# A decoder step on one core: sample scores with query and keys exchanged, constants resident from the head, prompt scores split into two rounded parts

## The chip, the cores and the metric

The kernel runs on one core of a Trainium2 chip. Its time is the device time of one execution in microseconds (us); the profile's span runs from the first to the last instruction of one profiled execution. The engines are PE (TensorE: matmuls and transposes), DVE (VectorE), ACT (ScalarE), POOL (GpSimd) and SP (which only issues DMAs here). TensorE's granted clock is either 1.2 GHz (shown as 0.50) or 2.4 GHz (1.00).

## The reference

One layer of a hybrid decoder for a prompt of 1024 tokens and for 8 samples of one token, each with 4096 cached positions. Four branches run side by side (stick-breaking attention, sparse attention, gated linear attention, cross-attention into a memory), are merged by gates, and a mixture of experts follows. The change touches the sparse attention of both groups and the start of the stick-breaking attention:

```
def nsa_attend(q, g, q_pos, kcmp, vcmp, ks_blk, vs_blk, kw, vw, kw_pos, rel_bias):
...
    ls = jnp.einsum('bqhd,bqkd->bqhk', q, ks_g).astype(jnp.float32) * scale
    ls = ls + rel_bias_lookup(rel_bias, dist_s).transpose(0, 1, 3, 2)
    p_s = masked_softmax(ls, (dist_s >= 0)[:, :, None, :])
    o_s = jnp.einsum('bqhk,bqkd->bqhd', p_s.astype(vs_g.dtype), vs_g)
```

q has 4 heads of 64; the selected, the window and the compressed keys have one head of 64 each. Everything is float32.

## The kernel before

The program is a row of blocks with a barrier between them, and in each block every engine's instructions stand in the order written by hand:

1. Projections of memory, samples and prompt (0 to 524 us). The first DMAs bring the constants that are always resident, `cst`.
2. The prompt's attention (524 to 886). First stick-breaking: 36 units (tile of 128 queries, block of 128 keys), whose scores PE forms from `QAbd`, the queries of two heads side by side in a block-diagonal buffer that POOL fills (`bdA`). Meanwhile POOL gathers pages of the samples' compressed keys and sums them (`cmp_gather`, `cmp_sum`). Then sparse attention: for each of 8 query tiles t eight jobs, four heads over the selected keys (t + 1 blocks of 128) and four over the window (at most 5 blocks). For a job PE forms the score (L1202), DVE adds the bias and takes the maximum (L1396, L1397), ACT takes the exponential (L1300), PE transposes (L1213), ACT copies (L1291), PE multiplies by the values (L1225). POOL copies a tile's queries into `QBbd` (L1096, `bdB`) and, between two tiles' copies, gathers and sums the pages that are left: two after tile 1, one after each later tile.
3. The samples' attention (886 to 1030). For each sample b, 33 x 128 selected keys lie as rows in `Ks`. `turn(b, g)` transposes four times 128 x 128 (L1592), ACT copies the result to `KT` (L1701), `score(b, g)` multiplies it (L1605), with 128 keys as the stationary operand and `qpair`, 8 columns, as the moving one, so that the scores stand with keys on partitions. DVE adds the bias in `sel_keys(b)` (L1759), and forms window and memory scores in `near_keys(b)` (L1747 to L1753). DVE's work on compressed keys and on the ranking of blocks stands between them. After sample 7 the softmax of all samples runs once, and then the values are multiplied.
4. Merge gates, and the mixture of experts (1030 to 2250).

In block 2 the constants that are not in `cst` are loaded as `late` at its start; PE waits for them (`c2_in`) before its first score, which adds the mask `causalneg`. SP then loads the lookup tables and the page table; DVE's program begins with a wait for the page table and with index work.

Of the kernel before, what the change touches and what calls it, by code (L numbers as in the profile page):

```python
# [22 lines left out]
F32 = mybir.dt.float32  # L23
# [8 lines left out]
KD = D // 128  # L32
# [45 lines left out]
def shape_constants():  # L78
# [16 lines left out]
    c["negtri"] = -1.0 * (a >= b)  # L95
    c["negones"] = -np.ones((128, 128))
    c["causal01"] = 1.0 * (a < b)
    c["causalneg"] = NEG * (a >= b)
# [76 lines left out]
def build(nc, I, O, consts_at, C_d, OH_d, RO_d, stages):  # L175
    ctx = ExitStack()
    with ctx:
# [26 lines left out]
        c_early, c_late = consts_at["negtri"][0], consts_at["onehot8"][0]  # L204
# [37 lines left out]
        arena = sb1("arena", [128, KD * NP1])  # L242
# [696 lines left out]
        acur = [late_w]  # L939

        def big(*dims, r=128):

            n = int(np.prod(dims))
            v = arena[0:r, acur[0]:acur[0] + n]
            acur[0] += n
            assert acur[0] <= KD * NP1, acur[0]
# [10 lines left out]
        keep = acur[0]  # L957
# [4 lines left out]
        kcT = big(16)  # L962
# [6 lines left out]
        after_bias = acur[0]  # L969
# [4 lines left out]
        QBbd = [big(2, 2, 128) for _ in range(2)]  # L974
        ring_at = acur[0]
# [3 lines left out]
        au = [big(512) for _ in range(2)]  # L979
        cursor[0] = 0  # L980
# [21 lines left out]
        late_ring = [arena[:, ring_at + 2048 * n:ring_at + 2048 * n + 2048] for n in range(2)]  # L1002
# [6 lines left out]
                 "kc_sq", "kc_r", "kc_n", "kc_tp", "kc_ready", "bd_zero", "bdA", "bdB", "z_done", "l_ready", "spA_ready",  # L1009
# [34 lines left out]
        def _(pool):  # L1044
# [18 lines left out]
            for b in QAbd + QBbd:  # L1063
                last = G.memset(b[:, :, :, :], 0.0)
            last.then_inc(S2["bd_zero"], 1)
            pool.wait_ge(S2["bd_zero"], 1)
            for t in range(NT):
# [3 lines left out]
                for a in range(2):  # L1071
                    for hh in range(2):
                        r = slice(64 * hh, 64 * hh + 64)
                        last = G.tensor_scalar(QAbd[t % 2][r, a, hh, :], TT[r, a, cols], 0.125, None, ALU.mult)
                last.then_inc(S2["bdA"], 1)
                first = sum(CMP_AT[0:t])
# [11 lines left out]
            for t in range(NT):  # L1088
# [4 lines left out]
                for a in range(2):  # L1093
                    for hh in range(2):
                        r = slice(64 * hh, 64 * hh + 64)
                        last = G.tensor_copy(QBbd[t % 2][r, a, hh, :], TT[r, 4 + a, cols])  # L1096
                last.then_inc(S2["bdB"], 1)
                if t:
                    pool.wait_ge(S2["bdB"], t + 1)
                    if t == 1:  # L1100
                        pool.wait_ge(S2["av_done"], len(units))
                        pool.wait_ge(S2["R_ready"], len(units))
                    for g in range(NCA + t if t > 1 else NCA, NCA + t + 1):
                        cmp_gather(g)
                        cmp_sum(g)

        @block.tensor
        def _(pe):
# [84 lines left out]
            for j in range(len(jobs) + 3):  # L1193
                if j < len(jobs):
                    t, h, kind = jobs[j]
                    k0, n = span(t, kind)
                    pe.wait_ge(S2["bdB"], t + 1)
# [38 lines left out]
                if t < NT and step == 3:  # L1236
                    if t:
                        pe.wait_ge(S2["oc2_read"], t)
                    for h in range(4):
                        last = MM(bank(7)[:, h * 16:h * 16 + 16], QBbd[t % 2][:, h // 2, h % 2, :], kcT, start=True, stop=True)  # L1240
# [74 lines left out]
        def _(dve):  # L1315
# [15 lines left out]
            def biases(u):  # L1331
# [15 lines left out]
                if u == 14:  # L1347
                    dve.wait_ge(S2["kc_tp"], 1)
                    V.tensor_copy(kcT[:, :], bank(7)[:, 128:144])
# [16 lines left out]
            dve.wait_ge(S2["c2_in"], 16)  # L1366
            for u in range(len(units) + 2):
                biases(u)
# [72 lines left out]
        acur[0] = keep  # L1441
# [40 lines left out]
        assert cursor[0] <= SMALL - 1024, cursor[0]  # L1482
# [1260 lines left out]
```

## Time and profile before

| what | value |
|---|---|
| median of 3 runs | 2251.76 us (2248.89 to 2252.11) |
| the profiled execution's own time | 2251.66 us |
| its span | 2249.7 us |
| PE busy | 1993.6 us (89%) |
| DVE, ACT, POOL busy | 844.7, 530.3, 446.1 us |
| mean granted clock | 0.910 |

The span is some 2 us shorter than the time of the execution, which also holds what lies ahead of the first and behind the last instruction. Busy shares are means over stages that differ much, so a stage has to be read for itself.

### The profile page before, as it was taken

The page shows a single profiled execution, that of the slowest core. Times are in us where ns is not written, and L with a number is a line of the kernel's source. Part 1 is how long each engine was busy: PE and PEld are TensorE (multiplying, and loading weights), DVE is VectorE, ACT ScalarE, POOL GpSimd, SP SyncE. Part 2 cuts the span into 40 slices and gives each one's busy share as a digit, 9 for nine tenths or more (in the row PEclk, how much of TensorE's full clock was granted, in tenths as well). Part 3 has the DMA queues.
Part 4 walks back from the last instruction along what each step waited for, and adds up shares of the span by engine and source line. Part 5 has one row for each costly group of instructions (what it writes and reads, how often), then busy time and mean ns, then how long its engine had stood idle before and what let it go on. Part 6 is the DMA issues. An engine that isn't in the chain of part 4 may idle for free. (4 is left out here: it accounts for less than half of the span.)

```text
span 2249.7 us, 26042 instructions
## 1 busy us (share of the span) xinstructions
PE 1993.6 (89%) x9948; PEld 1407.1 (63%) x9948; DVE 844.7 (38%) x1414; ACT 530.3 (24%) x1132; POOL 446.1 (20%) x548
## 2 busy tenths in 40 slices
PE   5899999977998997986999999999999669999991
PEld 2245555544645786975987787878644257777770
DVE  1233334332255764554666565622111321111114
ACT  1112322323465554212121212121000001111110
POOL 0000000002166520101123232311000043333313
PEclk9999999987898999558999999999999879999996
DMA  8010001002022211735455665534311069998116
GB/s 307 11 50 26 26 26 39 28 12 60 23 90 75 76 39 53 275 123 166 140 185 181 198 202 168 197 112 144 111 57 56 11 277 413 364 364 337 47 47 244
DMA packets 140981, 301.34 MB, mean 134 GB/s; under 512 B 28431, under 2 KB 92600, under 8 KB 127257
## 3 DMA queue, kind: packets, MB, share of 16 engines
q0 software_dynamic: 43840, 197.23, 23.7%
q1 hardware_dynamic: 97050, 102.85, 14.3%
q8 instruction: 63, 1.03, 0.2%
q14 instruction: 28, 0.23, 0.0%
HBM read 294.88 MB, written 36.59 MB: 147 GB/s over the span
## 5 line engine op out<-in xcount | busy, mean ns | idle before, releaser
L819 PE MATMUL PS<-arena,OT 128*128 128x492 f32 (+1 forms) x720 | 318.7, 593 | 7.5 <-ACT small L502 7.5
L2033 PE MATMUL PS<-rows_high,gate_high 128*128 128x344 f32 x768 | 263.4, 343 | 15.7 <-DVE rows_low L2155 15.7
L2034 PE MATMUL PS<-rows_low,gate_high 128*128 128x344 f32 x768 | 249.8, 325 | 0.0
L2035 PE MATMUL PS<-rows_high,gate_low 128*128 128x344 f32 x768 | 249.7, 325 | 0.0
L819 PEld LDWEIGHTS PS<-arena,OT 128*128 128x128 f32 (+1 forms) x720 | 127.5, 183 | 163.5 <-issue 150.9
L2033 PEld LDWEIGHTS PS<-rows_high,gate_high 128*128 128x128 f32 x768 | 148.7, 194 | 45.5 <-issue 38.7
L2034 PEld LDWEIGHTS PS<-rows_low,gate_high 128*128 128x128 f32 x768 | 148.4, 193 | 2.0
L2035 PEld LDWEIGHTS PS<-rows_high,gate_low 128*128 128x128 f32 x768 | 148.3, 193 | 0.0
L2289 PE MATMUL PS<-TT,small 128*128 128x512 f32 (+1 forms) x288 | 136.4, 635 | 1.5 <-PEq L193 1.5
L1974 POOL DMA_INDIRECT TT<-in_cache_sb_k,page_rows x64 | 61.4, 960 | 329.0 <-DVE TT L2126 283.7
L2039 PE MATMUL PS<-OT,small 128*128 128x344 f32 x384 | 126.5, 452 | 0.0
L2689 DVE TENSOR_TENSOR small<-small,PS 128x256 f32<-128x256 f32 x32 | 13.5, 421 | 300.5 <-ACT small L2647 300.5
L2081 ACT ACTIVATE small<-PS 128x344 f32<-128x344 f32 x96 | 43.9, 457 | 345.9 <-PE PS L2039 345.8
L2592 PE MATMUL PS<-TT,OT 128*128 128x256 f32 x512 | 118.4, 385 | 7.2 <-DMA arena_last<-in_w_eu,small 5.8
L2592 PEld LDWEIGHTS PS<-TT,OT 128*128 128x128 f32 x512 | 98.9, 194 | 34.4 <-issue 22.1
L2592 PE MATMUL PS<-arena_last,OT 128*128 128x256 f32 x512 | 115.7, 379 | 0.0
L2592 PEld LDWEIGHTS PS<-arena_last,OT 128*128 128x128 f32 x512 | 97.3, 190 | 13.2
L2289 PEld LDWEIGHTS PS<-TT,small 128*128 128x128 f32 (+1 forms) x288 | 54.3, 191 | 77.1 <-issue 77.1
L2171 DVE TENSOR_TENSOR small<-small,PS 128x344 f32<-128x344 f32 x72 | 36.7, 509 | 155.7 <-ACT small L2081 155.7
L1980 POOL DMA_INDIRECT TT<-in_cache_sb_v,page_rows x64 | 69.4, 1084 | 112.9 <-PE PS L2005 92.7
L442 POOL COPY VA<-small 128x256 f32 x8 | 3.2, 402 | 438.9 <-ACT small L502 438.9
L2039 PEld LDWEIGHTS PS<-OT,small 128*128 128x128 f32 x384 | 69.2, 188 | 19.2
(500 smaller groups left out, 3210.4 us busy)
## 6 DMA issues: line engine op xcount, KB each, us to landing
gate<-in_w_in SPq DMA_DIRECT2D x32, 512.0 KB, 5.9
slot_rows<-small SPq DMA_DIRECT2D x32, 512.0 KB, 3.2
arena<-in_w_in SPq DMA_DIRECT2D x5, 1968.0 KB, 19.1
OT<-in_x_prompt SPq DMA_DIRECT2D x8, 512.0 KB, 4.7
hT_scratch<-OT SPq DMA_DIRECT2D x8, 512.0 KB, 3.8
small<-in_w_branch SPq DMA_DIRECT2D x32, 128.0 KB, 7.5
arena_last<-in_x_prompt SPq DMA_DIRECT2D x8, 512.0 KB
normed_rows<-arena_last SPq DMA_DIRECT2D x8, 512.0 KB, 2.6
```

The costliest lines, as they stand in the source:

```text
L819: last = MM(bank(PBANK[c])[0:R, 0:CH], hTs[:, j, 0:R], W1[:, j, c * CH:(c + 1) * CH], start=(j == 0), stop=(j == KD - 1))
L1974: G.indirect_dma_start(kring[g % 3], None, sbk, bass.IndirectOffsetOnAxis(ap=idx_all.bitcast(U32)[:, 9 * (g // 8) + g % 8:9 * (g // 8) + g ...
L1980: G.indirect_dma_start(vring[g % 3], None, sbv, bass.IndirectOffsetOnAxis(ap=idx_all.bitcast(U32)[:, 9 * (g // 8) + g % 8:9 * (g // 8) + g ...
L2033: MM(G, H[:, k, :], hTh[:, k, cols], start=(k == 0), stop=False)
L2034: MM(G, H[:, k, :], hTl[:, k, cols], start=False, stop=False)
L2035: MM(G, L[:, k, :], hTh[:, k, cols], start=False, stop=(k == KD - 1))
L2039: last = MM(U, wbr[w % 2][:, a, :], OT[:, 2 * n + a, cols], start=(a == 0), stop=(a == 1))
L2081: A(sgm[u % 2], bank(u % 3)[:, 0:TC], ACT.Sigmoid).then_inc(sg_ready, 1)
L2171: V.tensor_tensor(mtmp, sgm[u % 2], U, ALU.mult).then_inc(mtmp_ready, 1)
L2289: last = MM(bank(2 * (t % 2) + half)[0:R, :], mT[:, k, C_(t)], wout[:, k, half * 512:half * 512 + 512], start=(k == 0), stop=(k == KD - 1))
L2592: last = MM(bank(n % 2)[:, m * DE:m * DE + DE], rowsT[n % 2][:, k, :], w[n][:, k, :], start=(k == 0), stop=(k == KD - 1))
L2689: V.tensor_tensor(hid[par], sil5[par], bank(par)[:, DE:2 * DE], ALU.mult).then_inc(S5["hid_ready"], 1)
```

## The change

Three things are done.

First, the masks `negtri` and `causalneg` move into the resident constants, which are loaded at the head of the program; PE waits for the rest only at its fifth step (x = 4) and DVE at its eighth. POOL clears only the off-diagonal halves of `QAbd`, and of the second buffer after the first one's queries are written; two heads' queries are written by one instruction.

Second, the prompt's sparse scores use the rounded format (`F32R`). `q_split` holds, for a head, the rounded query on its own 64 partitions and the rest (query less rounded query) on the other 64; `k_high` and `k_low` hold the rounded keys and the rest on all 128 partitions, twice the same 64 rows. Two matmuls, with `k_high` and with `k_low`, are summed. POOL makes all four parts, tile by tile, in place of its copies. The compressed keys are split in the same way by DVE. The buffers of stick-breaking attention are closed and their space is used for `k_high` and `k_low`, so the first keys wait for stick-breaking's last use of them.

Third, the samples' scores are formed the other way round: `qpair` is stationary, the 512 keys of a group stream, and the scores stand as 8 rows. ACT copies them into `score_rows` at partition 32 (b mod 4), and once four samples are in, `columns` transposes them back, group by group. `sel_keys(quad)` adds the bias for four samples at once, from two alternating banks.

```diff
-        c_early, c_late = consts_at["negtri"][0], consts_at["onehot8"][0]
+        c_early, c_late = consts_at["negones"][0], consts_at["onehot8"][0]
...
-            for b in QAbd + QBbd:
-                last = G.memset(b[:, :, :, :], 0.0)
-            last.then_inc(S2["bd_zero"], 1)
-            pool.wait_ge(S2["bd_zero"], 1)
+            def off_diagonal(b):
+                G.memset(b[64:128, :, 0, :], 0.0)
+                return G.memset(b[0:64, :, 1, :], 0.0)
+
+            off_diagonal(QAbd[0]).then_inc(S2["bd_zero"], 1)
...
-                for a in range(2):
-                    for hh in range(2):
-                        r = slice(64 * hh, 64 * hh + 64)
-                        last = G.tensor_copy(QBbd[t % 2][r, a, hh, :], TT[r, 4 + a, cols])
-                last.then_inc(S2["bdB"], 1)
+                halves = [slice(64 * hh, 64 * hh + 64) for hh in range(2)]
+                for hh, r in enumerate(halves):
+                    G.tensor_copy(q_split[t % 2][r, :, hh, :], TT[r, 4:6, cols]).then_inc(S2["q_high"], 1)
+                pool.wait_ge(S2["q_high"], 2 * (t + 1))
+                for hh, r in enumerate(halves):
+                    G.tensor_tensor(q_split[t % 2][halves[1 - hh], :, hh, :], TT[r, 4:6, cols], f32v(q_split[t % 2][r, :, hh, :]),
+                                    ALU.subtract).then_inc(S2["bdB"], 1)
+                    pool.wait_ge(S2["bdB"], 3 * t + hh + 1)
+                if t == 0:
+                    pool.wait_ge(S2["av_done"], len(units))
+                    pool.wait_ge(S2["R_ready"], len(units))
+                G.tensor_copy(k_high[:, :, cols], TT[:, 6:8, cols]).then_inc(S2["k_high"], 1)
+                pool.wait_ge(S2["k_high"], t + 1)
+                G.tensor_tensor(k_low[:, :, cols], TT[:, 6:8, cols], f32v(k_high[:, :, cols]), ALU.subtract).then_inc(S2["bdB"], 1)
+                pool.wait_ge(S2["bdB"], 3 * (t + 1))
...
-            pe.wait_ge(S2["c2_in"], 16)
+            pe.wait_ge(S2["bd_zero"], 1)
             for x in range(len(units) + 3):
                 u = x - 1
+                if x == 4:
+                    pe.wait_ge(S2["c2_in"], 16)
...
-                        last = MM(bank(2 * (j % 2), 2)[:, c:c + w], QBbd[t % 2][:, h // 2, h % 2, :],
-                                  TT[:, 6 + kind, k0 * 128 + c:k0 * 128 + c + w], start=True, stop=True)
+                        for part, ks in enumerate((k_high, k_low)):
+                            last = MM(bank(2 * (j % 2), 2)[:, c:c + w], q_split[t % 2][:, h // 2, h % 2, :],
+                                      ks[:, kind, k0 * 128 + c:k0 * 128 + c + w], start=(part == 0), stop=(part == 1))
...
-                if g == 0 and b >= 2:
-                    pe.wait_ge(S3["sel_used"], b - 1)
+                if i >= 2:
+                    pe.wait_ge(S3["row_evac"], i - 1)
+                to = bank(7 * (i % 2))[32 * (b % 4):32 * (b % 4) + 8, :]
                 if g < NKT - 1:
-                    for n in range(4):
-                        c = 8 * (4 * g + n)
-                        MM(bank(7 * (b % 2))[:, c:c + 8], KT[i % 4][:, n * 128:n * 128 + 128], qpair[:, b, :, :].rearrange("p a b -> p (a b)"),
-                                  start=True, stop=True)
+                    last = MM(to, qpair[:, b, :, :].rearrange("p a b -> p (a b)"), KT[i % 4][:, :], start=True, stop=True)
...
+            def columns(b, g):
+                at = NKT * (b // 4) + g
+                pe.wait_ge(S3["row_evac"], b * NKT + g + 1)
+                if at >= 2:
+                    pe.wait_ge(S3["sel_used"], at - 1)
+                for n in range(4 if g < NKT - 1 else 1):
+                    last = TR(bank(5 + at % 2)[:, 128 * n:128 * n + 128], score_rows[g][:, 128 * n:128 * n + 128], ident)
+                last.then_inc(S3["row_tp"], 1)
...
+            def rows(b, g):
+                i = b * NKT + g
+                act.wait_ge(S3["row_scored"], i + 1)
+                if b >= 4:
+                    act.wait_ge(S3["row_tp"], g + 1)
+                r, w = (slice(32 * (b % 4), 32 * (b % 4) + 8), 512) if g < NKT - 1 else (slice(32 * (b % 4), 32 * (b % 4) + 4), 128)
+                A(score_rows[g][r, :], bank(7 * (i % 2))[r, 0:w], ACT.Copy).then_inc(S3["row_evac"], 1)
...
-            def sel_keys(b):
-                dve.wait_ge(S3["sel_scored"], b + 1)
-                V.tensor_tensor(SC4[:, b, :, 0:NSEL], bank(7 * (b % 2))[:, 0:4 * NSEL].rearrange("p (r h) -> p h r", h=4),
-                                bsel.rearrange("p r h -> p h r"), ALU.add).then_inc(S3["sel_used"], 1)
+            def sel_keys(quad):
+                for g in range(NKT):
+                    at = NKT * quad + g
+                    dve.wait_ge(S3["row_tp"], at + 1)
```

Here is how the instructions stand on POOL where sparse attention begins: before, the copies for tiles 0 and 1, then the first of the gathers with its sums.

```order
L1096 COPY arena<-TT 64x128 x8
L1050 DMA arena<-in_cache_nsa_cmp_k,page_rows 128x2048
L1059 TENSOR_TENSOR arena<-arena 128x1024
L1059 TENSOR_TENSOR arena<-arena 128x512
L1059 TENSOR_TENSOR arena<-arena 128x256
```

And now, at the same place on POOL:

```order
L1114 CAST q_split0<-TT 64x2x128 x2
L1117 TENSOR_TENSOR q_split0<-TT,q_split0 64x2x128 x2
L1123 CAST k_high<-TT 128x2x128
L1125 TENSOR_TENSOR k_low<-TT,k_high 128x2x128
L1114 CAST q_split1<-TT 64x2x128 x2
L1117 TENSOR_TENSOR q_split1<-TT,q_split1 64x2x128 x2
L1123 CAST k_high<-TT 128x2x128
L1125 TENSOR_TENSOR k_low<-TT,k_high 128x2x128
L1065 DMA last_pages<-in_cache_nsa_cmp_k,page_rows 128x2048
```

Four copies of a tile have become six operations, and all of them stand ahead of the same gather; each later tile has the six between two gathers too.

On PE, sample 3 before, whose groups are transposes (L1592) and products of 8 columns (L1605):

```order
L1592 MATMUL PS<-cst,arena 128x128 x8
L1605 MATMUL PS<-small,VA 128x8 x4
L1592 MATMUL PS<-cst,arena 128x128 x4
L1605 MATMUL PS<-small,VA 128x8 x4
L1592 MATMUL PS<-cst,arena 128x128 x4
L1605 MATMUL PS<-small,VA 128x8 x4
L1594 MATMUL PS<-cst,arena 64x128
L1605 MATMUL PS<-small,VA 128x8 x4
L1608 MATMUL PS<-small,VA 128x4
```

And now sample 3 on PE, the last of a quad, with the transposes back (L1650) of VSt, VWt, KWt and small, which hold the rows of four samples:

```order
L1627 MATMUL PS<-cst,sample_pages 128x128 x8
L1639 MATMUL PS<-VA,small 8x512
L1627 MATMUL PS<-cst,sample_pages 128x128 x4
L1639 MATMUL PS<-VA,small 8x512
L1650 MATMUL PS<-cst,VSt 128x128 x4
L1627 MATMUL PS<-cst,sample_pages 128x128 x4
L1639 MATMUL PS<-VA,small 8x512
L1650 MATMUL PS<-cst,VWt 128x128 x4
L1629 MATMUL PS<-cst,sample_pages 64x128
L1639 MATMUL PS<-VA,small 8x512
L1650 MATMUL PS<-cst,KWt 128x128 x4
```

Four products have become one; samples 3 and 7 have 17 transposes more, samples 0 to 2 and 4 to 6 have none of these.

On DVE, around the same sample, the additions of the bias (`sel_keys`) stood one to a sample, here for sample 3, behind the three steps on compressed scores and ahead of the window and memory scores of sample 4:

```order
L1786 TENSOR_TENSOR small<-PS,arena 4x512
L1787 TENSOR_REDUCE small<-small 4x8
L1788 TENSOR_TENSOR small<-small 4x512
L1759 TENSOR_TENSOR TT<-PS,arena 128x4x33
L1747 TENSOR_TENSOR small<-TT 128x320 x4
```

And now on DVE at that place:

```order
L1856 TENSOR_TENSOR small<-PS,kept 4x512
L1857 TENSOR_REDUCE small<-small 4x8
L1858 TENSOR_TENSOR small<-small 4x512
L1823 TENSOR_TENSOR TT<-PS,kept 128x4x8 x16
L1827 TENSOR_TENSOR TT<-PS,kept 128x4 x4
L1806 TENSOR_TENSOR small<-TT 128x320 x4
```

Twenty additions for samples 0 to 3 stand where the one for sample 3 stood; those of samples 0 to 2 are gone from their places, and the other twenty stand behind the window scores of sample 7.

## Rows read from the trace of the kernel before

**Rows 1.** Windows: length, busy us by engine (instructions), granted clock, DMA share, GB/s

```profile
768.90:886.00 117.10, 113.21 (x767) 91.65 (x766) 77.41 (x124) 61.23 (x113) 23.45 (x33) 1.00 0.08 28
893.00:900.00 7.00, 0.19 (x2) 0.00 (x1) 2.36 (x4) 0.56 (x3) 0.58 (x1) 0.74 1.01 411
900.00:951.00 51.00, 49.87 (x262) 48.22 (x263) 25.28 (x44) 12.15 (x24) 7.29 (x8) 0.50 0.76 266
951.00:997.00 46.00, 45.77 (x216) 42.95 (x214) 28.41 (x56) 10.64 (x20) 3.96 (x5) 0.50 0.48 163
```

**Rows 2.** Timeline, head of the prompt's attention: start, us, instruction [idle before <-releaser]

```profile
529.42 2.07 PE L1160 MATMUL PS<-arena,TT 128*128 128x256 f32 x4 [7.45 <-DMA arena<-in_shape_table]
...
536.20 0.17 DVE L1319 TENSOR_SCALAR small<-small 128x8 f32<-128x8 int32 x1 [15.39 <-DMA small<-in_page_table]
```

**Rows 3.** Timeline of PE in sparse attention: tiles 0, 2 and 4 begin

```profile
706.01 1.19 PE L1202 MATMUL PS<-TT,arena 128*128 128x128 f32 x4 [6.35 <-POOL arena L1096]
...
731.34 0.91 PE L1202 MATMUL PS<-TT,arena 128*128 128x384 f32 x2 [0.71 <-POOL arena L1096]
...
761.60 1.02 PE L1202 MATMUL PS<-TT,arena 128*128 128x512 f32 x2
762.47 0.60 PE L1213 MATMUL PS<-cst,small 128*128 128x128 f32 x4
...
768.90 1.35 PE L1202 MATMUL PS<-TT,arena 128*128 128x512 f32 x4
```

**Rows 4.** Timeline of POOL in sparse attention

```profile
704.59 2.63 POOL L1096 COPY arena<-TT 64x128 f32<-64x128 f32 x8
707.49 0.99 POOL L1050 DMA_INDIRECT arena<-in_cache_nsa_cmp_k,page_rows  x1 [0.27 <-POOL arena L1096]
...
730.01 1.28 POOL L1096 COPY arena<-TT 64x128 f32<-64x128 f32 x4
...
738.15 5.28 POOL L1059 TENSOR_TENSOR arena<-arena 128x1024 f32<-128x1024 f32 x4 [5.60 <-DMA arena<-in_cache_nsa_cmp_k,page_rows]
743.51 0.32 POOL L1059 TENSOR_TENSOR small<-arena 128x64 f32<-128x64 f32 x1
```

**Rows 5.** Windows near the program's start, columns as in rows 1

```profile
44.00:50.00 6.00, 5.59 (x9) 1.16 (x10) 0.62 (x2) 0.39 (x1) 0.00 (x0) 0.50 0.91 244
56.00:80.00 24.00, 24.00 (x59) 5.22 (x58) 0.00 (x0) 1.71 (x3) 0.00 (x0) 1.00 0.05 22
```

**Rows 6.** Timeline of PE, the rounded format, in the merge gates

```profile
1052.42 0.32 PE L2034 MATMUL PS<-rows_low,gate_high 128*128 128x344 f32 x1
1052.58 0.32 PE L2035 MATMUL PS<-rows_high,gate_low 128*128 128x344 f32 x1
```

**Rows 7.** Groups of POOL by shape: busy us, mean ns, idle before

```profile
L1059 POOL TENSOR_TENSOR small<-small 128x256 f32<-128x256 f32 x8 | 7.3, 916 | 0.6
L1059 POOL TENSOR_TENSOR arena<-arena 128x256 f32<-128x256 f32 x8 | 5.9, 737 | 0.6
...
L442 POOL COPY VA<-small 128x256 f32 x8 | 3.2, 402 | 438.9 <-ACT small L502 438.9
```

**Rows 8.** Timeline of PE, a group of sample 4

```profile
954.24 1.09 PE L1592 MATMUL PS<-cst,arena 128*128 128x128 f32 x4
955.12 1.71 PE L1605 MATMUL PS<-small,VA 128*128 128x8 f32 x8
```

**Rows 9.** Timeline of ACT, a row of 512 on 4 partitions

```profile
948.97 0.61 ACT L1723 ACTIVATE small<-small 4x512 f32<-4x512 f32 x1
```

**Rows 10.** Timeline of DVE: small additions from PSUM, and the samples' end

```profile
834.86 0.25 DVE L1424 TENSOR_TENSOR small<-PS,arena 128x64 f32<-128x64 f32 x1
...
996.81 0.38 DVE L1759 TENSOR_TENSOR TT<-PS,arena 128x132 f32<-128x132 f32 x1 [5.41 <-PE PS L1608]
...
998.48 1.25 DVE L1827 TENSOR_REDUCE small<-TT 128x32 f32<-128x1056 f32 x1
```

**Rows 11.** Timeline of PE, the samples' projection near the start

```profile
45.03 35.70 PE L819 MATMUL PS<-arena,OT 128*8 128x492 f32 x80
```

More of the change, by code:

```diff
@@ L936, in build, with sb2 @@
         stage_over()
-        acur = [late_w]
+        projection_weights.close()
+        bias_cols = (NSEL + NWIN) * 4 + 64
+        kept = sb1("kept", [128, late_w + bias_cols])
+        late = kept[:, 0:late_w]
+        attention = first_stages.enter_context(ExitStack())
+        def sb2(stack, name, shape, dt=F32):
+            return stack.enter_context(nc.sbuf_tensor(name, shape, dt))
+        acur, area = [late_w], [kept]
         def big(*dims, r=128):
             n = int(np.prod(dims))
-            v = arena[0:r, acur[0]:acur[0] + n]
+            v = area[0][0:r, acur[0]:acur[0] + n]
             acur[0] += n
-            assert acur[0] <= KD * NP1, acur[0]
+            assert acur[0] <= area[0].shape[1], acur[0]
             if len(dims) == 2:
@@ L956, in build @@
         bcmp = big(64)
-        keep = acur[0]
+        acur[0], area[0] = 0, sb2(attention, "prompt_biases", [128, 4 * SEQ + 4 * 640 + 2 * 120 + 128 + 64 + 256 + 66 + 256])
         BS = big(4, SEQ)
@@ L968, in build @@
         ind_col = K("ind2", 64)[:, 0:1]
-        after_bias = acur[0]
+        oAs = big(256)
+        q_split = [sb2(attention, f"q_split{n}", [128, 2, 2, 128], F32R) for n in range(2)]
+        kc_split = sb2(attention, "kc_split", [128, 2, 16], F32R)
+        breaking = ExitStack()
+        acur[0], area[0] = 0, sb2(breaking, "stick_breaking", [128, 128 + 128 * NWIN + 64 + NEAR + 4 * NEAR + 2 * 512 + 9 * 512])
         OH1W = OHC + 128 * (NSEL - 1)
@@ L979, in build @@
         au = [big(512) for _ in range(2)]
+        breaking.close()
+        k_high, k_low = (sb2(attention, f"k_{n}", [128, 2, SEQ], F32R) for n in ("high", "low"))
+        last_pages = sb2(attention, "last_pages", [128, 2048])
+        f32v = lambda v: v.bitcast(F32)
         cursor[0] = 0
@@ L1001, in build @@
         NCA = 8
-        late_ring = [arena[:, ring_at + 2048 * n:ring_at + 2048 * n + 2048] for n in range(2)]
+        late_ring = [last_pages[:, :], VA[:, :, :].rearrange("p a b -> p (a b)")]
         cmp_buf = lambda g: cring[g % 3] if g < NCA else late_ring[g % 2]
@@ L1070, in _ @@
                     pool.wait_ge(S2["z_done"], sum(1 for u in units if u[0] <= t - 2))
-                for a in range(2):
-                    for hh in range(2):
-                        r = slice(64 * hh, 64 * hh + 64)
-                        last = G.tensor_scalar(QAbd[t % 2][r, a, hh, :], TT[r, a, cols], 0.125, None, ALU.mult)
+                for hh in range(2):
+                    r = slice(64 * hh, 64 * hh + 64)
+                    last = G.tensor_scalar(QAbd[t % 2][r, :, hh, :], TT[r, 0:2, cols], 0.125, None, ALU.mult)
                 last.then_inc(S2["bdA"], 1)
+                if not t:
+                    for b in (QAbd[1],):
+                        last = off_diagonal(b)
+                    last.then_inc(S2["bd_zero"], 1)
                 first = sum(CMP_AT[0:t])
@@ L1239, in _ @@
                     for h in range(4):
-                        last = MM(bank(7)[:, h * 16:h * 16 + 16], QBbd[t % 2][:, h // 2, h % 2, :], kcT, start=True, stop=True)
+                        for part in range(2):
+                            last = MM(bank(7)[:, h * 16:h * 16 + 16], q_split[t % 2][:, h // 2, h % 2, :], kc_split[:, part, :],
+                                      start=(part == 0), stop=(part == 1))
                     last.then_inc(S2["lc_done"], 1)
@@ L1436, in build @@
         stage_over()
-        acur[0] = keep
+        attention.close()
+        acur[0], area[0] = 0, sb1("sample_pages", [128, KD * NP1 - late_w - bias_cols])
         NR, NKR, NVR, NKT = 32, 3, 5, 5
@@ L1615, in sample @@
                         score(b, g - 1)
+                    if g >= 2 and b % 4 == 3:
+                        columns(b, g - 2)
                 score(b, NKT - 1)
+                if b % 4 == 3:
+                    for g in (NKT - 2, NKT - 1):
+                        columns(b, g)
             pe.wait_ge(S3["q8_in"], 32)
```

65 lines of the change are left out of this document (35 added, 30 removed).

## The prediction

> **What bounds the kernel now.** I read four views in this order: busy time by stretch, the timeline of each engine at the places that the diff touches, POOL's groups by shape, and one stretch near the program's start that happens to run the same shape of matmul as the new score.
>
> Tile 4 to 7 of the prompt's sparse attention (768.9 to 886.0) keep PE busy for 113 of 117 us at granted clock 1.00 [rows 1]; DVE is idle for a third of it and ACT for half. So what is taken from PE there is taken from the time. In the samples' stage (900 to 997) PE is busy too, for 95.6 of 97 us, but at granted clock 0.50, the 1.2 GHz level, throughout [rows 1]; DVE works 53.7 us of it and ACT about 23. The reader should see that this stage is PE's and that PE runs at half speed in it.
>
> At the head of the prompt's attention two waits stand side by side [rows 2]: PE waits 7.45 us for the table load and starts at 529.42, and DVE's first instruction waits until 536.20 for the page table, with all its index work still to come before its first operation on a score. PE's first scores are done before that.
>
> At the change from stick-breaking to sparse scores POOL is last: PE waits 6.35 us for its copies, and once more 0.71 us at tile 2 [rows 3]. POOL is then a chain: copies for tiles 0 and 1, two page gathers with their sums until tile 2's copies at 730.01, then one gather with its sums (731.29 to 743.83, 12.5 us) between one tile's copies and the next's [rows 4].
>
> **Tables from the head on.** 256 columns (128 KB) move from the load at 524 to the first load of the program. At 244 GB/s [rows 5] that is 0.5 us later at the head, where the first work waits for that queue, and 0.5 us sooner for the page table at the other end: counted as nothing together. PE starts some 3 us sooner, but DVE's first score operation is held by the page table and not by PE [rows 2]; this early start is worth nothing either, since nothing else consumes PE's scores. The stick-breaking queries take half as many POOL instructions of twice the width: not seen in the trace, counted as nothing.
>
> **Prompt's scores in two passes.** Each score of n blocks of 128 keys was an f32 matmul: four blocks take 0.87 us from start to start at full clock (761.60 to 762.47) [rows 3], 0.217 a block. The rounded format streams 344 columns in 0.16 us [rows 6]; two passes of 128 columns are then 0.119, so 0.10 us is saved a block. A lone fifth block I count as saving nothing, since each pass still loads 128 columns of weights. Tile t has four selected scores of t+1 blocks and four window scores of at most five: 32 + 40 + 44 + 48 = 164 blocks in tiles 4 to 7, 16.4 us; I take 16, for DVE's combining work will now and then be late.
>
> Against it stands POOL's preparation p of one tile. It was four copies in 1.28 us [rows 4]. It becomes two casts of 64x256 and one of 128x256, three subtractions of 256 columns, and five waits for its own results. No row shows a cast on POOL, nor a subtraction across partitions; the nearest are a copy of 128x256 at 0.402 us and an addition of 128x256 at 0.737 us, or 0.916 us while DVE was busier [rows 7]; an own wait costs 0.08 (743.43 to 743.51) [rows 4]. 3 x 0.40 + 3 x 0.737 + 5 x 0.08 = 3.8; with 0.916 it is 4.3. I take 4.0, nearest to the additions that run in this same stage. Bounds: 3.6 with casts at the old copies' 0.32, and 7.6 if every operation costs double.
>
> The Trainium skill ("SBUF — State Buffer", section "SBUF: two separate sides") says that GpSimd and VectorE lock one pair of ports against each other for whole instructions. The two prices of that addition agree with it, and by it p would be 4.3 or more and the saving below some 2 us smaller.
>
> The chain with p = 4.0: scores of tile 0 wait for 704.6 + p, tile 2 for 704.6 + 3p + 22.8 (the two gathers, 707.22 to 730.01) = 739.4 instead of 731.3, tile 3 for 739.4 + 12.5 + p = 755.9, tile 4 for 772.4 instead of 768.9 [rows 3, 4]. PE's own work for tiles 2 and 3 shrinks too, so it gets there waiting. So the wait that was 0.71 us at tile 2 becomes about 7. From tile 4 on PE is the bound again: 772.4 + 117.1 - 16 = 873.5 in place of 886.0, **12 us less**. With p = 3.6 it is 14 less. Each us more on p costs five until tile 4 and up to eight when the whole chain binds; p = 7.6 gives -12 + 5 x 3.6, 6 more than before.
>
> **Samples' scores turned round.** A group of 512 keys took four transposes (954.24 to 955.12, 0.88 us) and four products of 8 columns, each with 128 columns of weights (1.71 us) [rows 8], at half clock. Now qpair's 8 columns are the weights and 512 keys stream: at full clock 0.87 us as a score of four blocks does [rows 3], at half clock twice that. At equal clock the new product costs what the old did. In addition come 34 transposes back (17 for four samples), 0.11 us each at full, 0.22 at half; on ACT a copy of 8x512 for every group, as dear as 4x512, 0.61 us [rows 9]; on DVE 40 small additions from PSUM instead of 8 of 132 columns at 0.38 [rows 10]. Their price: 0.25 us for 64 columns [rows 10]; half of the columns, 0.21, 8.4 us in all.
>
> So everything hangs on the clock. The stretch 45 to 81 us runs just this shape: 8-column weights, 492 moving columns, f32 [rows 11]. It is granted 0.50 in its first 6 us, and 1.00 from 56 to 80 [rows 5]. I expect the same here: half clock for the first sample, then full, with a few dips where PE waits.
>
> With full clock a sample costs PE 4 x (0.44 + 0.87) + 0.35 = 5.6 us and ACT 4 x 1.2 + 0.55 = 5.4. Then DVE is the bound: its 53.7 us less 8 x 0.38, plus 8.4, is 59, and with some 3 us of gaps between dependent steps 62. It starts at 900.3, waits once, about 6 us, for the compressed keys behind sample 0, and ends with a sum and a maximum that ended at 999.73 (998.48 + 1.25) [rows 10] and takes 2.5: 900.3 + 62 + 6 + 2.5 = 971, 29 less. PE and ACT need 8 x 5.6 plus about 10 for the rest, 55, so they fit; the keys' gathers have to come in 60 us instead of 97, at 1.6 times the 217 GB/s that 266 and 163 make in the mean, some 350 where 411 have been reached (893 to 900) [rows 1]: tight, not yet binding. For dips of the clock, each a few us at half speed, I take 4 off: **25 less**. Bounds: 31 less if even the first wait shrinks, and 11 more if the clock stays at 0.50 (34 x 0.22 = 7.5, and some 3.5 for DVE's additions that hold the transposes back at samples 3 and 7).
>
> **Sum.** 12 + 25 = 37 off the profiled execution's 2251.66 us (span 2249.7), which is 0.1 from the median 2251.76: **2215 us**.
>
> **Rivals.**
> *Clock dips through the samples.* PE waits for DVE at samples 2 and 5, and falls to 0.50 after each; the stretch of 44 to 50 shows that coming back takes about 6 us. With half the stage at 0.50 PE's 55 us become 73, and with its waits for DVE at the start, in the middle and at the end some 87 of the old 100: 12 off this stage instead of 25, 2251.7 - 12 - 12 = 2228. For it: the small products before sample 1 ran at 0.50 as well. Against it: DVE is the bound by then, so dips are mostly hidden.
> *The turning does nothing.* If the granted clock stays at 0.50 here as it was before, the stage costs 11 more and the sparse saving pays it: 2251. Against it stands the 56 to 80 row.
> *POOL's casts at double price.* p = 7.6: sparse attention 6 slower, samples 25 faster: 2233.
> *Slower than before.* One mechanism, POOL's split: if casts into the rounded format or subtractions across partitions are slow on POOL, the chain binds all eight tiles and tile 7's scores wait for 727.4 + 62.5 + 8p. It has then some 33 us of its own, the largest part of the 101 that tiles 4 to 7 have left. With the samples' 25 gained it turns the change slower when 727.4 + 62.5 + 8p + 33 exceeds 911, at p = 11; p = 12 gives 2260. For it: no row of a cast on POOL. Against it: a plain copy and an addition there cost 0.40 and 0.74.
>
> **How the numbers follow.** Both gains at about these sizes 0.66, clock dips 0.14, clock at half 0.08, POOL at double price 0.06, slower 0.06. Time 2215. The likeliest case reaches from 14 + 31 + a few off (2203) to 2225; the dips and POOL's double price reach 2233 and a little beyond, and the range 2200 to 2240 leaves out the half clock and the slower case, 14 in 100, and a little at the lower end. A change under 0.2% (4.5 us) can't be told from none here. Faster 0.86, same 0.08, slower 0.06.
>
> **What would show it.** Right: granted clock near 1 from the second sample on, product L1639 starting every 1.3 us, DVE nearly without idle from 912 to the end of the stage, mx_ready near 975 where it was near 1000; in the sparse stage one PE wait of some 7 us for POOL at tile 2, a smaller one at tile 3, and tiles 6 and 7 each about 4.5 us shorter; POOL's four lines per tile summing to about 4 us. The start of the prompt's attention should show PE early and DVE's first score operation where it was. Wrong: clock 0.50 through the samples; POOL waits at tiles 5 to 7; key gathers that land after PE has asked for them, which would make DMA the bound of the samples' stage and cost some of its 25.

## The result, and the profile after

The changed kernel takes 2220.57 us in the median of three runs (2218.69 to 2228.18), the kernel before 2251.76: a ratio of 0.9891 with a 95% interval of 0.9856 to 0.9927, 25 us less in the ratio's terms and 31 in the two medians. The prediction was 2215, with 2200 to 2240 as its range. A second measurement on another chip (e5, below) gave 0.9889 (0.9853 to 0.9926). So the direction and the size of the whole hold. The profile shows that the two halves of the sum do not: the samples gave what was predicted, the prompt's scores gave almost nothing.

The windows of the profile after, with the columns of [rows 1]: a stretch of stick-breaking, tiles 4 to 7 of the prompt's sparse attention, and the samples' stage in two parts.

```profile
560.00:610.00 50.00, 49.62 (x293) 34.73 (x292) 13.43 (x27) 24.29 (x44) 5.59 (x6) 0.97 0.08 27
768.75:882.50 113.75, 106.08 (x765) 99.55 (x764) 81.57 (x124) 60.37 (x112) 31.77 (x41) 0.91 0.09 29
898.00:948.00 50.00, 45.19 (x227) 19.77 (x228) 36.39 (x79) 28.02 (x56) 8.79 (x9) 0.91 0.93 331
948.00:974.00 26.00, 22.18 (x93) 8.18 (x91) 22.06 (x55) 14.54 (x29) 2.83 (x3) 0.96 0.63 212
```

Against [rows 1], the samples' stage runs at granted clock 0.91 and 0.96 instead of 0.50, PE's weight loads fall from 91 to 28 us, and the stage is over at 974 instead of 1000. Tiles 4 to 7 start at the same time as before (768.75 and 768.90). The two windows do not end at the same instruction; up to tile 7's last transposes (L1234 at 885.17, now L1262 at 882.70) the tiles take 113.95 us instead of 116.27, at a clock of 0.91 instead of 1.00. PE's busy time has fallen by 7 us there, and the time by 2.3.

The following table says where the 32.8 us between the two profiled executions come from. Its times are starts in the timelines of PE, POOL and DVE.

| place | before | after | difference so far |
|---|---|---|---|
| POOL's first copies or casts for the sparse queries | 704.59 | 694.61 | -10.0 |
| tile 0's scores of compressed keys (L1240, now L1269) | 709.64 | 701.88 | -7.8 |
| the same of tile 4 | 779.41 | 778.13 | -1.3 |
| first transposes of the samples' head (L1620, now L1667) | 889.00 | 886.62 | -2.4 |
| first turned page (L1592, now L1627) | 900.32 | 897.92 | -2.4 |
| the samples' last maximum ends | 999.73 | 973.66 | -26.1 |
| end of the span | 2249.7 | 2216.9 | -32.8 |

Ten us were gained in stick-breaking, where the prediction counted nothing; the sparse stage then lost 7.6 of them; the samples gained 23.7; and 6.7 came behind the samples. The next fences show the sparse stage. First PE's timeline at tiles 0 and 2, and at the boundary from tile 4 to tile 5:

```profile
698.46 0.45 PE L1230 MATMUL PS<-k_high,q_split 128*128 128x128 f32 x1 [12.02 <-POOL k_low L1125]
...
729.91 0.69 PE L1230 MATMUL PS<-k_high,q_split 128*128 128x384 f32 x1 [6.38 <-POOL k_low L1125]
...
803.47 1.52 PE L1253 MATMUL PS<-VSt,small 128*128 128x64 f32 x12 [2.12 <-DVE small L1444]
804.80 1.04 PE L1269 MATMUL PS<-kc_split,q_split 128*128 128x16 f32 x8
...
806.57 1.50 PE L1241 MATMUL PS<-cst,small 128*128 128x128 f32 x6
```

The two waits for POOL are those that the prediction named. The third is not: L1253 is the first product with the next tile's values. It needs the PSUM bank that DVE's L1443 and L1444 empty of the finished tile. From 806 to 812, starting 2.5 us after this wait, the granted clock is 0.52, and the same six transposes (L1241) take 1.50 us; at 800.53, before the wait, they took 0.82. The wait costs twice, once while PE stands still and once more at half clock. DVE's timeline at that place, and POOL's beside it:

```profile
800.12 0.17 DVE L1434 TENSOR_SCALAR small<-small 128x12 f32<-128x12 f32 x1
800.31 0.23 DVE L1435 RECIPROCAL small<-small 128x12 f32<-128x12 f32 x1
800.58 1.95 DVE L1436 TENSOR_TENSOR small<-small 128x12 f32<-128x12 f32 x1
802.56 0.42 DVE L1443 TENSOR_TENSOR small<-PS,small 128x256 f32<-128x256 f32 x1
802.91 0.41 DVE L1444 TENSOR_TENSOR small<-PS,small 128x256 f32<-128x256 f32 x1
```

```profile
694.61 0.85 POOL L1114 CAST q_split<-TT 64x256 fp32r<-64x256 f32 x2
695.54 1.52 POOL L1117 TENSOR_TENSOR q_split<-TT,q_split 64x256 fp32r<-64x256 f32 x2
697.12 0.40 POOL L1123 CAST k_high<-TT 128x256 fp32r<-128x256 f32 x1
697.59 0.72 POOL L1125 TENSOR_TENSOR k_low<-TT,k_high 128x256 fp32r<-128x256 f32 x1
...
800.14 5.17 POOL L1074 TENSOR_TENSOR last_pages<-last_pages 128x1024 f32<-128x1024 f32 x4 [4.75 <-DMA last_pages<-in_cache_nsa_cmp_k,page_rows]
```

L1436 multiplies 12 columns. In its quickest case that takes 0.17 us; here it takes 1.95, from 800.58 to 802.53. POOL's last row gathers four additions, of 1024, 512, 256 and 128 columns. Listed by shape, the first of them takes 2.36 us:

```profile
L1074 POOL TENSOR_TENSOR last_pages<-last_pages 128x1024 f32<-128x1024 f32 x1 | 2.4, 2362 | 4.7 <-DMA last_pages<-in_cache_nsa_cmp_k,page_rows 4.7
```

So it runs from 800.14 to 802.50, and L1436 ends 0.03 us after it. Over the eight tiles L1436 takes between 0.17 and 2.06. At the next boundary it is L1434 that takes 1.81 us (from 828.28), again until POOL's addition of 1024 columns (from 827.68) is over. In the kernel before, the same two instructions took this long over the eight tiles (shortest, median and longest in ns):

```profile
L1402 DVE TENSOR_SCALAR small<-small x8: 162/166/1124, 719.7 to 879.1; 128x12 f32<-128x12 f32 x8
L1404 DVE TENSOR_TENSOR small<-small x8: 173/174/506, 720.2 to 879.6; 128x12 f32<-128x12 f32 x8
```

From tile 4 on neither took more than 0.43 us there. At the two boundaries that are slow now, POOL's additions then began 4 to 5 us ahead of DVE's instructions (798.89 against 803.03, 825.20 against 830.27). Now POOL's longer split brings the additions later and the shorter tiles bring the instructions sooner, so that they meet (800.14 and 800.12). POOL's first four rows above are the split that the prediction priced: 694.61 to 698.31, 3.7 us, where the prediction had 4.0. The first two entries in the list of PE's waits in 690 to 890 us (in total, times, longest):

```profile
PE PS L1230 <- POOL k_low L1125: 18.4, 2, 12.0
PE PS L1253 <- DVE small L1444: 9.4, 7, 2.8
```

Before, the second of these was 3.6 us in three places, all ahead of tile 4; of the 9.4 us now, 5.1 lie behind tile 4's scores of compressed keys. In the samples' stage, the timeline of PE in sample 7 and of DVE at the stage's end (answering [rows 8, 10]):

```profile
962.58 1.02 PE L1639 MATMUL PS<-VA,small 128*8 128x512 f32 x2 [0.25 <-ACT VA L1748]
963.53 0.66 PE L1627 MATMUL PS<-cst,sample_pages 128*128 128x128 f32 x4
964.12 1.02 PE L1639 MATMUL PS<-VA,small 128*8 128x512 f32 x2
965.07 0.66 PE L1650 MATMUL PS<-cst,VSt 128*128 128x128 f32 x4
```

```profile
908.97 0.68 DVE L1845 TENSOR_REDUCE small<-small 64x8 f32<-64x512 f32 x1 [6.19 <-ACT small L1774]
...
966.25 0.55 DVE L1823 TENSOR_TENSOR TT<-PS,kept 128x32 f32<-128x32 f32 x4
...
972.41 1.25 DVE L1894 TENSOR_REDUCE small<-TT 128x32 f32<-128x1056 f32 x1
```

A group of 512 keys now takes PE 1.54 us (962.58 to 964.12) where 0.88 went on the four transposes alone before [rows 8]. DVE is what ends the stage: from 925.6 on it has no wait longer than 1.1 us.

### The profile page after: what moved, and what is told of

The parts are those of the page before. It is cut to its first block and busy times, and to the rows that moved or that the text cites. A ratio compares the mean times of both kernels' runs of the same rounds, so it can differ in the third digit from the quotient of the medians.

```text
span 2216.9 us, 25866 instructions
## 1 busy us (share of the span) xinstructions
PE 1946.7 (88%) x9790; PEld 1355.0 (61%) x9790; DVE 851.3 (38%) x1452; ACT 550.1 (25%) x1172; POOL 462.0 (21%) x548
```

## The experiments

All ratios are against the kernel before, run on the same chip beside the kernel named. Two columns of the table are read from the timeline of PE in the profile of each kernel: from tile 0's to tile 4's scores of compressed keys, and from there to the first transposes of the samples' head. They measure the two halves of the sparse stage apart from what came before. Each profile is of a single execution. The old sparse code stands in four of them (before, e1, e8, e11): in tiles 4 to 7 it takes 108.3 to 109.6 us, but in tiles 0 to 3 it takes 69.8 to 79.2, so that a difference of a few us in that column shows nothing.

| kernel | median us | ratio, 95% interval | tiles 0 to 3 | tiles 4 to 7 |
|---|---|---|---|---|
| before (its own profile) | 2251.76 | 1 | 69.8 | 109.6 |
| changed (its own profile) | 2220.57 | 0.9891 (0.9856 to 0.9927) | 76.3 | 108.5 |
| e1 turned samples alone | 2225.20 | 0.9885 (0.9854 to 0.9917) | 79.2 | 108.3 |
| e2 samples as before | 2244.45 | 0.9995 (0.9970 to 1.0019) | 77.7 | 111.7 |
| e3 scores in f32 | 2215.96 | 0.9867 (0.9838 to 0.9896) | 71.9 | 108.4 |
| e4 weights one step sooner | 2211.96 | 0.9829 (0.9802 to 0.9856) | 76.6 | 95.3 |
| e5 the changed kernel again | 2224.48 | 0.9889 (0.9853 to 0.9926) | 78.4 | 114.9 |
| e6 f32, weights sooner | 2213.26 | 0.9851 (0.9817 to 0.9886) | 75.0 | 111.3 |
| e7 one pass | 2210.82 | 0.9835 (0.9798 to 0.9871) | 76.0 | 102.7 |
| e8 old samples and a wide product | 2265.87 | 1.0087 (1.0062 to 1.0112) | 72.2 | 109.0 |
| e9 weights sooner, gather later | 2195.61 | 0.9784 (0.9755 to 0.9813) | 65.0 | 95.4 |
| e10 gather later | 2217.06 | 0.9860 (0.9830 to 0.9890) | 66.2 | 108.6 |
| e11 no narrow products | 2228.61 | 0.9916 (0.9882 to 0.9949) | 76.3 | 108.4 |
| e12 short sums | 2198.86 | 0.9772 (0.9745 to 0.9799) | 62.6 | 94.7 |

**The change taken apart (e1, e2, e3).** The first theory was that the samples gave all of the gain, that two passes lose what they save, and that stick-breaking's ten us belong to the new head; the rival was the prediction's own sum. e1 is the kernel before with only the samples' lines of the diff. e2 is the changed kernel with the samples' lines of before. e3 undoes the passes:

```diff
-                for part, ks in enumerate((k_high, k_low)):
-                    last = MM(..., q_split[t % 2][:, h // 2, h % 2, :], ks[...], start=(part == 0), stop=(part == 1))
+                last = MM(..., q_split[t % 2][:, h // 2, h % 2, :], TT[:, 6 + kind, ...], start=True, stop=True)
```

together with POOL's four plain copies a tile in place of the split.

> The kernel before with the samples' scores turned round and nothing else. Both theories give the samples' part alone: the stage's last maximum ends near 976 instead of 999.7, with the clock at 1.00 for most of 900 to 970, and 2228 (24 less than before). If the turning gained only because the stage started at another point of the clock's pattern, the clock stays near 0.50 and the time is that of before or some 10 above.

> The changed kernel with the samples' scores as they were before; two passes and the new head stay. Theory A (the two passes lose what they save, the new head gains 9 in stick-breaking): 2246 to 2248, 4 to 6 less than before. Theory B (the prediction's: two passes gain 12, the earlier end of stick-breaking is chance): 2240 or less. If stick-breaking ends near 700 again and A holds, 2255.

> The changed kernel with the prompt's scores as one f32 product again and POOL's plain copies; head and turned samples stay. Theory A: stick-breaking ends near 687 as in the changed kernel, tiles 4 to 7 take 117 again, and the time is 2214 to 2218, some 3 to 6 less than the changed kernel. Theory B: 2232, 12 more than the changed kernel.

e1 measured 26 us less than before: turning the samples gives the whole gain by itself. e2, two passes and the new head without it, is 0.9995: a gain of 12 from the passes would be 0.9947, outside its interval. e3 came out 5 us under the changed kernel, where 12 over it was expected if the passes paid; its interval does not tell 5 from nothing, but it excludes the 12. Two passes as they stand here are worth nothing, or a little less.

**Why the passes pay nothing (e4, e6, e7).** In e4 DVE works out the finished tile's twelve weights (L1434 to L1436) one step sooner, ahead of the products that need the bank; nothing else moves:

```diff
-                if step == 2 and t >= 1:
+                if step == 1 and t >= 1:
                     T = t - 1
                     dve.wait_ge(S2["p_ready2"], 8 * t)
...
+                if step == 2 and t >= 1:
+                    T = t - 1
                     weight = lambda n: cB[:, T % 2, 4 * n:4 * n + 4][:, :, None].broadcast_to([128, 4, 64])
```

> The changed kernel, but VectorE works out a finished tile's twelve weights one step sooner, so that the bank which the next tile's values need comes free up to 3 us sooner. Theory A (tiles 4 to 7 are held by VectorE at each tile's end, and TensorE's clock falls after each such wait): the 9.4 us of waits of line 1253 fall to 3 or less, the stretches at 0.50 after them go, tiles 4 to 7 take 105 instead of 113, 2211 to 2214. Rival (TensorE's own work or POOL's chain is what holds these tiles): within 2 us of the changed kernel.

Tiles 4 to 7 take 95.3 us in place of 108.5, a larger gain than was expected. Their windows side by side, first of the changed kernel (its own profile, then e5's), then of e4 and of e9, the columns as above:

```profile
778.10:884.00 105.90, 97.89 (x701) 91.68 (x699) 74.17 (x110) 55.10 (x101) 24.23 (x29) 0.90 0.09 30
```

```profile
781.00:894.00 113.00, 103.47 (x705) 96.87 (x703) 75.61 (x111) 54.99 (x101) 24.20 (x29) 0.85 0.07 23
```

```profile
786.00:879.00 93.00, 88.49 (x700) 82.58 (x699) 70.92 (x110) 53.85 (x101) 24.38 (x29) 0.99 0.09 30
```

```profile
768.90:862.00 93.10, 89.10 (x700) 82.86 (x699) 70.91 (x110) 53.85 (x101) 30.46 (x35) 0.99 0.13 44
```

The same 700 matmuls keep PE busy for 88 us at clock 0.99, and for 98 and 103 at 0.90 and 0.85. In e4 waits for that bank are left at only four tile boundaries (5.1 us, most of it in one wait of 3.2 before tile 3), and behind tile 4 there is none. Behind tile 4 L1434 and L1436 take 0.17 us each time: the earlier place also takes them out of the way of POOL's long additions. So a few us on DVE, at a place where something waits, were worth 13 us.

> The prompt's scores as one f32 product again, and the tile's weights one step sooner as well. Theory A (two passes lose at tiles 0 to 3, by POOL's split, what they save in tiles 4 to 7 once VectorE no longer holds them): 2210 to 2214, as two passes with the early weights had. Theory B (with VectorE out of the way the saving on TensorE comes through): 8 to 12 more than two passes with the early weights, 2220 to 2224.

> The changed kernel with the second pass, the one with the keys' low part, left out; all of POOL's split stays. It takes some 0.06 us a block from TensorE, 9 us in tiles 4 to 7 and some 4 before. Theory A (VectorE at the tiles' ends and POOL before tile 4 hold the stage): TensorE's waits at line 1251 grow by some 3 us or more over the 9.4, and the time is within 4 us of the changed kernel. Theory B (TensorE's own work holds tiles 4 to 7): 8 to 12 less, 2208 to 2212.

e6 is e3 and e4 together. In f32 the earlier weights move nothing in tiles 4 to 7 (111.3 after 108.4), because with f32 products there was hardly a wait to take away (0.2 us behind tile 4 in e3). In these tiles e4 is 16 us shorter than e6, at the same clock of 0.98, which is the saving that the prediction worked out. The times of the whole do not show it: the medians are 2211.96 and 2213.26 on two chips, some 5 us apart in the ratios' terms, and e6's is the time that theory A named. The profiled execution of e6 was the longest of its six (2227.96 us); where its other executions were shorter is not shown. e7 leaves out the product with the keys' low part, so its scores are those of rounded keys. It gained 12 us on the changed kernel run beside it (e5), what theory B said, although the waits at L1253 stayed at 9.5. So the strong form of theory A, that DVE sets the length of these tiles, is wrong: PE's work still counts in every tile. What DVE adds is a wait and a stretch at half clock at the boundary, and these ate the passes' saving.

**Who makes DVE late, and the stall at tile 2 (e12, e10, e9).** In e12 POOL leaves out four of the five additions of each late page sum, so that the samples' compressed keys are wrong:

```diff
                 for n, w in enumerate((1024, 512, 256, 128, 64)):
+                    if g >= NCA and w > 64:
+                        pool.sem_inc(S2["cmp_half"], 1)
+                        continue
```

e10 and e9 keep all of POOL's work, and put off one of the two gathers that stood between tile 1 and tile 2; e9 has e4's edit besides:

```diff
-                    for g in range(NCA + t if t > 1 else NCA, NCA + t + 1):
+                    for g in (NCA + t - 1,) if t < NT - 1 else (NCA + t - 1, NCA + t):
```

> The changed kernel with four of the five additions of each late page sum left out (the eight sums from tile 1 on; the compressed keys of the samples are then wrong), some 5 us of POOL's time a gather. Theory A (POOL's additions hold tile 2, and slow VectorE's small instructions at the tiles' ends): the wait at tile 2 goes, lines 1434 and 1436 take 0.17 us each every time instead of up to 2.06, the waits for line 1444 fall from 9.4 to 6 or less, 2208 to 2212. Rival (VectorE's small instructions are long by their own waits): lines 1434 and 1436 stay as they are, and only the 6 us at tile 2 go, 2214 to 2218.

> The changed kernel with the put-off gather alone, weights where they were. Theory A: the wait at tile 2 goes, some 6 us less than the changed kernel, while tiles 4 to 7 keep their 108 to 115 and their waits for line 1444: 2215 to 2218. If TensorE's work alone held tiles 4 to 7, they would take 95 here too, and the time would be 2203 to 2207.

> Two passes, the tile's weights one step sooner, and POOL's second page gather of tile 1 put off: one gather and its sums a tile, the left-over one behind tile 7's split. Theory A (POOL's two gathers in a row hold tile 2): TensorE's wait of 6.4 us at tile 2 goes, the tiles before tile 4 take about 70 us instead of 76.6, tiles 4 to 7 stay at 95, 2203 to 2207. Rival (the stall only moves to tile 3, since POOL does as much as before): 2210 to 2214.

In e12 the weights' line was left where the change has it, and yet tiles 4 to 7 take 94.7 us. Its longest multiplication of twelve columns (L1439 there) and its waits for the bank:

```profile
L1439 DVE TENSOR_TENSOR small<-small x8: 173/175/390, 722.1 to 858.2; 128x12 f32<-128x12 f32 x8
```

```profile
PE PS L1256 <- DVE small L1447: 3.9, 7, 0.9
```

With POOL's long additions gone the instruction takes 0.39 us at most, and the waits fall from 9.4 to 3.9. POOL's additions made DVE late. The Trainium skill ("SBUF — State Buffer", section "SBUF: two separate sides") says that GpSimd and a VectorE instruction with two inputs from SBUF hold a shared pair of ports against each other for whole instructions. The rows agree: at most 0.39 us without the long additions, and up to 2.06 beside an addition of 1024 columns (2.36 us), with whose end its own falls together. The prediction used that rule for POOL's price alone; it was DVE's twelve columns that paid.

e10 shows the other half by itself. The wait at tile 2 is gone, tiles 0 to 3 take 66.2 us instead of 76 to 78, and tiles 4 to 7 stay at 108.6. e9 has both: 65.0 and 95.4, **2195.61 us, ratio 0.9784**. It is the best of all the full kernels, 1.05% (some 24 us) better than the change and by the medians 52 us, by the ratio 49, better than the kernel before on its chip.

**What sets the clock in the samples' stage (e8, e11).** The prediction took a stretch of wide products at clock 1.00 as a sign that the turned product would bring the clock up. e8 adds that wide product to the kernel before in samples 4 to 7, its result unread; e11 takes the narrow ones away there, but for one product of 4 columns at the end of each sample.

```diff
                         MM(bank(7 * (b % 2))[:, c:c + 8], KT[i % 4][:, n * 128:n * 128 + 128], qpair[:, b, :, :]..., start=True, stop=True)
+                    if b >= 4:
+                        MM(bank(5)[0:8, :], qpair[:, b, :, :]..., KT[i % 4][:, :], start=True, stop=True)
```

```diff
-                    for n in range(4):
+                    for n in range(4 if b < 4 else 0):
```

> The kernel before, with its scores of samples as they were, and beside them in samples 4 to 7 one more product of 512 columns for each group of keys, whose result nobody reads. Theory (the clock follows the wide product): granted clock 0.50 until sample 4, then 1.00; samples 4 to 7 fall from 48 us to about 40 although TensorE does more, 2240 to 2243. Rival (the clock is set by something else, the small transposes or the weight loads): the clock stays at 0.50, the extra products cost 30, 2280.

> The kernel before, its 8-column products of samples 4 to 7 left out but for the last of each sample, the transposes kept; those samples' selected scores are then wrong. Theory (the 8-column products with their 128-column weights hold the clock down): 1.00 from sample 4 on. Rival (only a wide product brings it up): 0.50 to the end of the stage. The time is near 2228 to 2235 either way, since VectorE's 30 us are then the bound; the granted clock decides.

The windows of e8 (samples 0 to 3; 4, 5 and most of 6; the end of 6 and 7), and then of e11 (samples 0 to 3, and three stretches behind):

```profile
904.00:954.00 50.00, 49.19 (x260) 47.55 (x259) 24.56 (x43) 11.74 (x25) 7.49 (x8) 0.50 0.75 259
954.00:1002.00 48.00, 48.00 (x158) 28.36 (x157) 21.84 (x41) 7.07 (x13) 1.87 (x2) 0.50 0.32 110
1002.60:1017.00 14.40, 14.15 (x84) 8.62 (x83) 5.50 (x12) 3.42 (x7) 1.87 (x2) 1.00 0.40 135
```

```profile
903.00:950.00 47.00, 46.20 (x246) 44.77 (x247) 22.01 (x39) 10.95 (x22) 6.69 (x8) 0.50 0.77 256
953.80:955.20 1.40, 0.62 (x3) 0.40 (x3) 1.30 (x4) 0.84 (x3) 0.59 (x1) 1.00 1.02 427
960.00:964.00 4.00, 3.99 (x19) 3.12 (x18) 3.71 (x7) 1.98 (x4) 0.00 (x0) 0.56 0.41 145
964.80:970.00 5.20, 3.67 (x26) 2.89 (x27) 4.92 (x12) 2.41 (x5) 1.40 (x2) 1.00 0.86 291
```

e8 went the rival's way for 48 us: wide products beside the narrow ones ran at 0.50 and made the kernel slower. Then, at 1002.6, within sample 6 and in the midst of the same mix of work, the clock rose, and narrow and wide products ran at 1.00 for the 14.4 us that were left. Why it rose there stays open. e11, with the narrow products left out, has 1.00 within 4 us of the last one, though little but transposes is left and PE waits between them; it falls back in places (0.56 in 960 to 964), and over 950 to 974.6 it is 0.71. So once the narrow products are gone the clock rises, and no wide product is needed for that. That the narrow ones alone hold the clock down is not shown: e8's sample 7 has them at 1.00.

## Why the prediction was right, and where it was not

**Samples: right, by its own steps.** Clock near 1 (0.91 and 0.96), DVE the bound, its first wait about 6 us (6.19 at 908.97), the end at 973.66 where about 975 was named: 23.7 less, predicted 25. Three terms were off without weight: four small additions take 0.55 together, 0.14 each and not 0.21, 5.1 us in all in place of 8.4; PE's transposes back hold DVE up by 2.4 us at each of samples 3 and 7; and a group takes PE 1.54 us and not 1.31, which hides behind DVE. The reason given for the clock was half right: the turned product did run at full clock for most of the stage, as in the stretch that was taken as a guide, but a wide product is not what raises it (e8, e11).

**POOL's split: its price and its wait right.** 3.7 us a tile for 4.0, and a wait of 6.38 at tile 2 for about 7; the smaller wait that was named for tile 3 did not come. Tiles 0 to 3 are 6.5 us longer than before in the two profiles, where the prediction had tile 4 start 3.5 later, but executions of the old code alone differ by more than that. That the wait costs time is shown by e10. One reading is not borne out: the dearer price of POOL's addition, 0.916 us, was put to a busier DVE, but DVE was busy for 40.0 of the 82 us in which it was paid (622 to 704) and for 50.9 of the 69.8 us of tiles 0 to 3, where the addition took 0.737.

**Prompt's tiles 4 to 7: wrong.** The step that failed is "So what is taken from PE there is taken from the time", which made 16 us of saving into 16 us of time. PE's share of busy time said nothing of the one place in each tile where it can come to wait for DVE. That wait was 3.6 us in three places, none of them behind tile 4; with shorter tiles, and with DVE's short instructions beside POOL's long additions, it is 9.4 in seven, and the two longest, 2.12 and 2.79 us in tiles 5 and 6, are each followed by some 6 us at half clock. The saving itself was sized rightly: with the wait out of the way tiles 4 to 7 go from 109.6 to 95.3 (e4), 14 of the 16.

**Stick-breaking: not foreseen, and open.** The signs at the head came true: PE started 4 us sooner (525.36 for 529.42), and DVE's first operation on a score came at 538.33 for 539.86, in a block that itself began 1.3 us sooner. The ten us arose behind it. In 560 to 610 us the granted clock was 0.97 in the changed kernel and in e2, e3, e5, e7, e9 and e10; it was 0.80 to 0.83 in the four kernels with the old head (before, e1, e8, e11), but also in e4, e6 and e12, which have the new one. e5, which was to tell the head from chance, began POOL's split at 695.85, near the 694 named for the head; but e4, with the same instructions up to there, began it at 702.09, so the head alone does not set it. Whether halving POOL's query instructions or the earlier start favours the better case, or chance does, these runs do not settle. It is worth some 8 us of an execution, and e1 without it is as fast as the change.

**The total** was near by luck, because misses cancelled: 12 us were promised in the sparse stage, which lost 7.6 instead; ten in stick-breaking and 6.7 behind the samples were not promised. The last are no part of the change: from the first turned page to the end e2, with the samples' stage of before, takes 1341.9 us where the kernel before took 1349.4. Nor do they go with either code: from the end of DVE's last sum over the samples' scores (L1838, now L1905) to the end of the span the kernel before takes 1243.5 us and e11, with the same code there, 1238.0; the changed kernel takes 1236.7 and e12 1243.2.

## What to carry to other kernels

Before counting a saving on the busiest engine, list the waits it still has and what each hangs on: a wait of 1 us at a tile's boundary can grow when the tile shrinks, and can cost its length again in clock. Work that releases a buffer belongs as early as its inputs allow, and its short instructions away from another engine's long ones. Where products with few moving columns and full weights fill a stretch, look at the granted clock and try the operands exchanged before counting instructions: here that took the stage from 0.50 to 0.91 and 0.96.

## What was not expected of the hardware

A multiplication of twelve columns on DVE took 0.17 to 2.06 us, by what POOL was doing; the longest ones ended with POOL's addition of 1024 columns. A wait of 2.12 us on PE was followed, from 2.5 us after its end, by some 6 us in which transposes took 1.50 us in place of 0.82, although PE was busy throughout. The Trainium skill ("TensorE: Matmul & The Clock Gate", section "HAM oscillation — how this bites in real kernels") describes the same pattern for waits on loads that come back in each turn of a loop; here the wait was shorter, and was for another engine. And PE was busy for all of 48 us in e8's samples 4 to 6 at clock 0.50: being busy did not bring the clock up there, until it rose within sample 6 with the same mix of work.
